# The last column pair of the last layer in three runs of tokens, the final 128 tokens normalised as rows

## The edit

The 520 tokens of the last column pair are taken in three runs: tokens 260 to 519 (part 0), 128 to 259 (part 1) and 0 to 127 (part 2). Parts 0 and 1 are normalised and joined as columns, as before. Row blocks 3, 4 (the 8 sample tokens), 2 and 1 are turned between chunks of the products of part 2. For part 2 the residual `hT` of block 0 is turned into rows and copied to `yr` early; ScalarE multiplies `y` of these tokens by the norm weight; the weighted tiles are turned into rows unscaled, tile 7 after the last product. Their squares are summed over partitions with `acc` and `sq` as weights and ones as 8 moving columns, which gives one number per token on its partition. ScalarE takes the root of 128x1, VectorE the reciprocal, and one instruction for each half of the columns multiplies the turned rows by it and adds the residual's rows. `keep_awake` in this stage is gone.

```diff
+    PARTS = [slice(HALF, T), slice(P, HALF), slice(0, P)]
+    LAST_BANKS = [(0, 1), (2, 6), (4, 5)]
+    SUM_BANKS = {"mix": (0, 4), "down": (7, 7, 7)}
+    ROW_BANKS = {"h0": (3, 5), 3: (0, 1), 4: (3, 2), 2: (0, 1), 1: (3, 6), 0: (2, 4)}
...
 @@ SyncE
-            for t in range(2):
-                sp.wait_ge(act_kept, 2 * t + 2)
-                sp.dma_start(c.dram["y_prompt"][0, t * P:(t + 1) * P, :], yr[:, t, :]).then_inc(y_written, 16)
+            for i, t in enumerate((3, 4, 2, 1)):
+                sp.wait_ge(act_kept, 2 * i + 4)
+                dst = c.dram["y_prompt"][0, t * P:(t + 1) * P, :] if t < QT else c.dram["y_sample"][:, 0, :]
+                sp.dma_start(dst, yr[0:rows_of(t), t, :]).then_inc(y_written, 16)
             for kk in range(2):
+                sp.wait_ge(rows_done, kk + 1)
                 half = slice(kk * NG, (kk + 1) * NG)
...
+                sp.dma_start(c.dram["y_prompt"][0, 0:P, half], yr[:, 0, half]).then_inc(y_written, 16)
 @@ TensorE
             for m in range(2):
                 for chunk in range(NCHUNK):
-                    for k in range(CK):
-                        last_product(1, m, chunk, k)
+                    last_products(1, m, chunk)
                     if m == 0 and chunk == 0:
-                        sum_squares("down", 0, MF + MF - 2)
-                    if m == 1 and chunk == 1:
-                        pe.wait_ge(joined["down"], KD)
-                        turn_rows(0)
-                    if m == 1 and chunk == 2:
-                        pe.wait_ge(last_kept, 2)
-                        turn_rows(1)
-            sum_squares("down", 1, 2 * MF)
-            pe.wait_ge(act_kept, 4)
-            keep_awake(c, 3, 12)
-            for kk in range(2):
-                for k in range(4):
-                    pe.wait_ge(joined["down"], KD + kk * 4 + k + 1)
-                    for t in (2, 3, 4):
-                        mm = turn(t, kk, k)
...
+                        sum_part(0, 2 * LAST + 2)
+                    if m == 0 and chunk == 2:
+                        turn_rows(c.hT, ROW_BANKS["h0"], 0)
+            for chunk in range(NCHUNK):
+                last_products(2, 0, chunk)
+                if chunk == 0:
+                    pe.wait_ge(rooted["down"], 1)
+                    sum_part(1, 2 * LAST + 4)
+                if chunk == 1:
+                    pe.wait_ge(joined["down"], KD)
+                    turn_rows(c.hT, ROW_BANKS[3], 3)
+                if chunk == 2:
+                    pe.wait_ge(act_kept, 2)
+                    pe.wait_ge(last_kept, 3)
+                    turn_rows(c.hT, ROW_BANKS[4], 4)
+            for chunk in range(NCHUNK):
+                last_products(2, 1, chunk)
+                if chunk == 1:
+                    pe.wait_ge(joined["down"], 2 * KD)
+                    pe.wait_ge(act_kept, 4)
+                    turn_rows(c.hT, ROW_BANKS[2], 2)
+                if chunk == 2:
+                    pe.wait_ge(act_kept, 6)
+                    pe.wait_ge(last_kept, 4)
+                    turn_rows(c.hT, ROW_BANKS[1], 1)
+                    pe.wait_ge(y_gained, LAST)
+                    for tile in range(4):
+                        mm = turn(y, ROW_BANKS[0][0], 0, tile)
+                    mm.then_inc(y_turned, 1)
+                    pe.wait_ge(last_kept, 5)
+                    for tile in range(4, KD - 1):
+                        turn(y, ROW_BANKS[0][1], 0, tile)
+            total = ps[:, SUM_BANKS["down"][2], 0:NB]
+            pe.wait_ge(rooted["down"], 2)
+            nc.tensor.matmul(total, acc[:, 0, 0:P], c.ones[:, 0:NB], start=True, stop=False)
+            pe.wait_ge(squared["down"], 2 * LAST + 5)
+            nc.tensor.matmul(total, sq[:, 0, 0:P], c.ones[:, 0:NB], start=False, stop=False)
+            pe.wait_ge(squared["down"], 2 * LAST + 6)
+            nc.tensor.matmul(total, sq[:, 1, 0:P], c.ones[:, 0:NB], start=False, stop=True).then_inc(summed["down"], 1)
+            pe.wait_ge(last_kept, 6)
+            turn(y, ROW_BANKS[0][1], 0, KD - 1).then_inc(y_turned, 1)
 @@ ScalarE
+            act.wait_ge(squared["down"], 2 * LAST)
+            for tile in range(LAST):
+                nc.scalar.mul(y[:, tile, 0:P], y[:, tile, 0:P], gain(3, tile)).then_inc(y_gained, 1)
+            root_down(0)
+            keep_rows(0, 0, ROW_BANKS["h0"])
+            for m in range(2):
+                keep_last(1, m)
+            root_down(1)
+            keep_rows(2, 3, ROW_BANKS[3])
+            keep_rows(4, 4, ROW_BANKS[4])
+            keep_gained(0)
+            keep_rows(6, 2, ROW_BANKS[2])
+            keep_rows(8, 1, ROW_BANKS[1])
+            keep_gained(1)
+            act.wait_ge(summed["down"], 3)
+            nc.scalar.activation(rs[:, 0, 0:1], ps[:, SUM_BANKS["down"][2], 0:1], ACT.Sqrt, bias=c.eps[:]).then_inc(rooted["down"], 1)
 @@ VectorE
+            for part in range(2):
+                for m in range(2):
+                    add_last(part, m)
+                join_last(part)
+            dve.wait_ge(rooted["down"], 3)
+            ve.reciprocal(rs[:, 0, 0:1], rs[:, 0, 0:1]).then_inc(recip["down"], 1)
+            dve.wait_ge(recip["down"], 3)
+            dve.wait_ge(act_kept, 2)
+            for kk in range(2):
+                half = slice(kk * NG, (kk + 1) * NG)
+                dve.wait_ge(y_turned, 11 + kk)
+                ve.scalar_tensor_tensor(yr[:, 0, half], ps[:, ROW_BANKS[0][kk], :], rs[:, 0, 0:1], yr[:, 0, half],
+                                        ALU.mult, ALU.add).then_inc(rows_done, 1)
```

More of the change, by code:

```diff
@@ L851, in stage_glu_mlp, with tokens, width @@
         c.sem(f"{name}_{s}") for s in ("h_squared", "h_added", "h_summed", "h_rooted", "h_recip"))
-    y_turned, act_kept, dve_kept, y_written = (c.sem(f"{name}_y_{s}") for s in ("turned", "kept_act", "kept_dve", "written"))
+    y_turned, act_kept, rows_done, y_gained, y_written = (c.sem(f"{name}_y_{s}") for s in ("turned", "kept_act", "rows_done", "gained", "written"))
     def cols(h):
         return slice(h * HALF, (h + 1) * HALF)
+    def tokens(buf, which):
+        return buf[:].rearrange("p h t -> p (h t)")[:, which]
+    def width(part):
+        return PARTS[part].stop - PARTS[part].start
     def gain(which, k):
@@ L876, in stage_glu_mlp @@
     B1, B2, B7, B6, B4, B5, B3 = 0, 1, 2, 6, 4, 5, 3
-    LAST_BANKS = {(0, 0): 0, (0, 1): 1, (1, 0): 2, (1, 1): 6}
-    SUM_BANKS = {"mix": (0, 4), "down": (7, 4)}
-    Y_BANKS = [(3, 5), (0, 1), (3, 5), (0, 1), (7, 2)]
+    PARTS = [slice(HALF, T), slice(P, HALF), slice(0, P)]
+    LAST_BANKS = [(0, 1), (2, 6), (4, 5)]
+    SUM_BANKS = {"mix": (0, 4), "down": (7, 7, 7)}
+    ROW_BANKS = {"h0": (3, 5), 3: (0, 1), 4: (3, 2), 2: (0, 1), 1: (3, 6), 0: (2, 4)}
     def up_slot(q):
@@ L917, in _ @@
                 sp.dma_start(wt[:, :, at:at + 2 * P], down_w[:, chunk * CK:(chunk + 1) * CK, r * 2 * P:(r + 1) * 2 * P]).then_inc(d_landed[d % 4], 16)
-            for t in range(2):
-                sp.wait_ge(act_kept, 2 * t + 2)
-                sp.dma_start(c.dram["y_prompt"][0, t * P:(t + 1) * P, :], yr[:, t, :]).then_inc(y_written, 16)
+            for i, t in enumerate((3, 4, 2, 1)):
+                sp.wait_ge(act_kept, 2 * i + 4)
+                dst = c.dram["y_prompt"][0, t * P:(t + 1) * P, :] if t < QT else c.dram["y_sample"][:, 0, :]
+                sp.dma_start(dst, yr[0:rows_of(t), t, :]).then_inc(y_written, 16)
             for kk in range(2):
+                sp.wait_ge(rows_done, kk + 1)
                 half = slice(kk * NG, (kk + 1) * NG)
-                for t in (2, 3, 4):
[L924 to L932, removed]
+                sp.dma_start(c.dram["y_prompt"][0, 0:P, half], yr[:, 0, half]).then_inc(y_written, 16)
+            sp.wait_ge(y_written, 16 * 6)
         @block.tensor
@@ L1074, in _, with last_products, sum_part, turn @@
                 part(B3, lambda k: s[:, 3, k], lambda k: hid[:, k0 + KC + k, cols(1)], fresh, ends, step_done)
-            def last_product(h, m, chunk, k):
+            def last_products(part, m, chunk):
                 wt, lo, hi = down_slot(STEPS + chunk)
                 at = (lo, hi)[m]
[L1079 to L1082, removed]
-                    mm.then_inc(last_filled, 1)
-            def turn(t, kk, k):
+                for k in range(CK):
+                    kk = chunk * CK + k
+                    mm = nc.tensor.matmul(ps[:, LAST_BANKS[part][m], 0:width(part)], wt[:, k, at:at + P], hid[:, kk, PARTS[part]],
+                                          start=(kk == 0), stop=(kk == KF - 1))
+                if chunk == NCHUNK - 1:
+                    mm.then_inc(last_filled, 1)
+            def sum_part(part, n):
+                pe.wait_ge(added["down"], n)
+                nc.tensor.matmul(ps[:, SUM_BANKS["down"][part], 0:width(part)], c.ones[:], tokens(acc, PARTS[part]),
+                                 start=True, stop=True).then_inc(summed["down"], 1)
+            def turn(src, bank, t, tile):
                 n = rows_of(t)
```

(60 more changed lines are left out.)

## The program it belongs to

```python
def rms_norm(x, g):
    y = xf * lax.rsqrt(jnp.mean(xf * xf, axis=-1, keepdims=True) + EPS)
    return (y * g.astype(jnp.float32)).astype(x.dtype)

def sq_relu_mlp(x, w1, w2):
    h = jax.nn.relu(x @ w1)
    return (h * h) @ w2
...
    hp = hp + rms_norm(sq_relu_mlp(rms_norm(hp, g[2]), mlp_w1[i], mlp_w2[i]), g[3])
    hs = hs + rms_norm(sq_relu_mlp(rms_norm(hs, g[2]), mlp_w1[i], mlp_w2[i]), g[3])
```

## Baseline

| | |
|---|---|
| measured time, median of 3 | 1540.44 us |
| lowest and highest | 1536.71 and 1542.99 us |
| the profiled execution's own time | 1543.49 us |
| its span | 1541.8 us |
| mean granted TensorE clock | 0.983 |
| PE busy | 1485.5 us (96%) |
| DVE busy | 875.2 us (57%) |
| ACT busy | 419.5 us (27%) |
| chain that ended last, by line | L964 21%, L948 5%, L1080 4% |
| last product of the kernel (L1080) ends, by the chain | 1526.34 us |

### Profiler output for the unedited kernel

One profiled execution on the slowest core, in us unless ns is written; L12 is line 12 of the kernel. 1 busy time (PEld: TensorE's weight loads), 2 busy tenths in 40 slices (PEclk: granted clock), 3 DMA queues, 4 the chain that ended last, 5 costly groups with the idle time before them and its releaser, 6 DMA issues. The chain is left out here.

```text
span 1541.8 us, 25565 instructions
## 1 busy us (share of the span) xinstructions
PE 1485.5 (96%) x9579; PEld 1228.8 (80%) x9579; DVE 875.2 (57%) x1924; ACT 419.5 (27%) x1064; POOL 353.9 (23%) x478
## 2 busy tenths in 40 slices
PE   8999999888898999999999999899999999999998
PEld 7878899555465788888888888688888888888886
DVE  2654344677653877555567743681385556776413
ACT  3011243677730162333300000433341111000001
POOL 0000300365552319995000008180000000000000
PEclk9999799899999999999999999999999999999999
DMA  8445471311188624544344320613131322322201
GB/s 270 131 108 139 147 211 57 95 37 49 49 289 301 155 82 155 193 156 165 113 147 139 124 89 0 273 57 118 55 109 56 110 76 88 110 82 82 82 28 56
DMA packets 143053, 184.33 MB, mean 120 GB/s; under 512 B 31323, under 2 KB 101667, under 8 KB 141907
## 3 DMA queue, kind: packets, MB, share of 16 engines
q1 hardware_dynamic: 139794, 174.31, 34.6%
q0 software_dynamic: 3136, 8.39, 1.6%
HBM read 163.42 MB, written 29.69 MB: 125 GB/s over the span
## 5 line engine op out<-in xcount | busy, mean ns | idle before, releaser
L2487 POOL TENSOR_SCALAR att_p<-att_p,att_tot,gates 128x512 f32<-128x512 f32 (+3 forms) x128 | 79.4, 632 | 67.9 <-DVE att_tot L2409 67.9
L294 PE MATMUL psum<-xT,l_w 128*128 128x260 f32 x384 | 87.2, 388 | 5.2 <-ACT nsa_y L493 3.2
L294 PEld LDWEIGHTS psum<-xT,l_w 128*128 128x128 f32 x384 | 73.9, 193 | 17.5 <-ACT nsa_y L493 3.6
L948 PE MATMUL psum<-xT,l_w 128*128 128x260 f32 x384 | 85.2, 383 | 1.6 <-PEq L113 1.6
L948 PEld LDWEIGHTS psum<-xT,l_w 128*128 128x128 f32 x384 | 72.8, 190 | 12.9 <-issue 1.8
L2060 PE MATMUL psum<-cmp_xt,cmp_w 64*128 64x256 f32 (+2 forms) x640 | 79.8, 393 | 0.4 <-DVE cmp_xt L1984 0.4
L964 PE MATMUL psum<-l_up_t,l_w_sums 128*128 128x260 f32 x336 | 78.2, 382 | 0.0
L2402 DVE CUSTOM_DVE_ANT_0 att_p<-psum,causal 128x512 f32<-128x512 f32 (+3 forms) x128 | 57.5, 487 | 35.9 <-PE psum L2248 35.3
L2457 ACT ACTIVATE att_p<-att_p,att_low 128x512 f32<-128x512 f32 (+3 forms) x128 | 70.8, 556 | 4.6 <-DVE att_low L2402 4.1
L964 PEld LDWEIGHTS psum<-l_up_t,l_w_sums 128*128 128x128 f32 x336 | 63.8, 190 | 9.8
L2060 PEld LDWEIGHTS psum<-cmp_xt,cmp_w 64*128 64x128 f32 x640 | 68.4, 216 | 0.5 <-DVE cmp_xt L1984 0.5
(11 more groups left out here) (566 smaller groups left out, 3188.3 us busy)
## 6 DMA issues: line engine op xcount, KB each, us to landing
l_w<-in_mlp_w SPq DMA_DIRECT2D x16, 2048.0 KB, 8.1
l_w<-in_mlp_w SPq DMA_DIRECT2D x32, 1024.0 KB, 5.1
proj_w<-in_nsa_w_in SPq DMA_DIRECT2D x4, 2048.0 KB, 10.1
cmp_raw<-in_cache_kv_cmp SPq DMA_DIRECT2D x24, 256.0 KB, 3.0
xT<-in_cache_kv_cmp SPq DMA_DIRECT2D x24, 256.0 KB, 3.0
sa_more<-in_cache_kv_sel POOLq DMA_DIRECT2D x44, 128.0 KB, 6.0
sa_more<-in_cache_kv_sel SPq DMA_DIRECT2D x34, 128.0 KB, 7.7
hT<-in_cache_kv_cmp SPq DMA_DIRECT2D x16, 256.0 KB, 3.0
```

What stands on the lines that cost most here:

```text
L294: mm = nc.tensor.matmul(ps[:, n % 8, 0:HALF], w[s][:, k, m * P:(m + 1) * P], src[:, kk, cols(h)], start=(kk == 0), stop=(kk == last))
L948: mm = nc.tensor.matmul(ps[:, n % 8, 0:HALF], w[s][:, k, m * P:(m + 1) * P], src[:, kk, cols(h)], start=(kk == 0), stop=(kk == last))
L2487: ve.tensor_scalar(pr[:, n % PR, par, 0:w], pr[:, n % PR, par, 0:w], tot[:, n % PR, par:par + 1], c.gates[:, i, gate:gate + 1], ALU.mult, ...
```

## Timing with the edit

The kernel needs nearly the same time, 0.35% less.

| | median | runs | lowest to highest |
|---|---|---|---|
| kernel before | 1542.60 us | 6 | 1536.71 to 1545.71 |
| changed kernel | 1536.04 us | 6 | 1530.84 to 1539.29 |

The ratio is 0.9965, 95% interval 0.995 to 0.9981: the kernel is 0.35% faster. Of 1542.6 us that is 5.4 us, and the interval reaches from 2.9 to 7.7 us. The quotient of the two medians alone would be 0.9957, inside the same interval. The measured 1536.04 us lie inside the predicted range of 1532.0 to 1539.5 us.

The account below looks back on a forecast made before the run. TensorE's stream of products was taken to bound the time until the last product, then a serial tail. 8.9 us saved less 4.5 gave 4.4 us gain, or about 5; predicted 1535.8 us, range 1532.0 to 1539.5 us.

Parts of the forecast that it names:

- The size of the tail: Behind the last product: the serial tail of 15.4 us becomes 6.5 us, 8.9 us shorter.
- 2.8 us of work: Behind the last product: square 0.3, sum 0.5, root and reciprocal 0.4, two row instructions about 0.69 each, gaps 0.2 us.
- 3.7 us from the end of the last computation to the end of the span: End of the span: the time after the last copy's end at 1538.11 us in the kernel before, predicted to stay.
- what came back: TensorE's stream ahead of the last product: added transposes, one more sum and narrower products cost 4.5 us of the gain.
- 31 more transposes: Ahead of the last product: 47 transposes instead of 16, at 0.11 to 0.13 us each, 3.7 us more.
- The prediction's other figure: Whole kernel: a gain of about 5 us instead of 4.4 us when some transposes hide their loads better.
- The additional sum of 132 columns: TensorE's stream ahead of the last product: one more sum of 132 columns, costing 0.2 us.
- The 64 products of 260 columns: TensorE's stream: they become 128 of 132 or 128 columns; 256 records take 28.7 instead of 28.1 us, 0.6 us more.
- The net of both sides: Whole kernel: 8.9 us off the tail less 4.5 us added to the stream, a gain of 4.4 us.
- The rival that did not come: TensorE's 256 narrow records: unhidden weight loads, about 0.16 us each, add 12 us, about 1548 us; slower by over 0.5%: 0.04.
- nothing holds TensorE inside the stream: TensorE's stream: no wait, since VectorE has joined part 1 several microseconds before its rows are turned.

## Looking back

### Why the prediction was right, and which of its terms were off

**Main cause.** The gain is the serial work behind the last product. It fell from 15.4 to 5.8 us, and 4.2 us of the 9.6 us came back as more work of TensorE ahead of the last product; 5.4 us remain, 0.35% of the time, the measured ratio of 0.9965. Before, 260 tokens went through a reciprocal of 1.78 us and eight joined tiles of 0.74 us each; the last of their transposes, copies and stores followed the last join. The timeline of the kernel before, behind its last product:

```profile
1528.52 1.78 DVE L1257 RECIPROCAL l_rs<-l_rs 128x260 f32<-128x260 f32 x1 [1.31 <-ACT l_rs L1161]
1530.33 0.89 DVE L1271 SCALAR_TENSOR_TENSOR glu_y<-glu_y,g_cols,l_rs 128x260 f32<-128x260 f32 x2
...
1535.58 0.77 DVE L1276 TENSOR_TENSOR hT<-hT,glu_y 128x260 f32<-128x260 f32 x2
...
1537.21 1.05 ACT L1231 COPY l_y_rows<-psum 128x512 f32<-128x512 f32 x2 [1.44 <-PE psum L1087]
...
1537.82 0.81 SPq L931 DMA_DIRECT2D out_y_prompt<-l_y_rows  x2
```

In the changed kernel one number per token sits on the token's own partition: root and reciprocal take 0.26 and 0.16 us, and two instructions, 1.41 us together, finish 128 tokens. The groups of the changed kernel show both ways side by side (busy us, mean ns | idle before):

```profile
L1357 DVE SCALAR_TENSOR_TENSOR glu_y<-glu_y,g_cols,l_rs 128x260 f32<-128x260 f32 x8 | 3.8, 481 | 0.0
...
L1351 DVE RECIPROCAL l_rs<-l_rs 128x260 f32<-128x260 f32 x1 | 1.8, 1778 | 1.9 <-ACT l_rs L1197 1.9
L1523 DVE SCALAR_TENSOR_TENSOR l_y_rows<-psum,l_rs,l_y_rows 128x512 f32<-128x512 f32 x2 | 1.4, 746 | 0.0
...
L1351 DVE RECIPROCAL l_rs<-l_rs 128x132 f32<-128x132 f32 x1 | 1.0, 978 | 1.8 <-ACT l_rs L1197 1.8
...
L1517 DVE RECIPROCAL l_rs<-l_rs 128x1 f32<-128x1 f32 x1 | 0.2, 163 | 12.5 <-ACT l_rs L1287 12.5
```

**The row path brings more than the third run of tokens.** With the three runs of tokens alone, the last 128 still normalised as columns, the tail was 10.6 us, the stream and tail together 2.2 us shorter than before, and the kernel measured 0.9997 of before (0.9982 to 1.0012). With the row path alone, for a last run of 256 tokens, the tail was 7.7 us, both together 3.6 us shorter with an allowance for 4 tokens that changed places, and the kernel measured 0.9977 (0.9963 to 0.9991). Together they give 5.4 us, somewhat less than 2.2 and 3.6: the row path saves 3.1 us on 128 tokens (43.45 to 40.31 us of stream and tail) and 3.6 us on 256. These splits are of one execution each. The times alone show that the row path gains and that the three runs alone do not bring the whole gain; they do not tell the three runs alone from the kernel before (1.000 lies in that interval), nor the row path alone from the whole change (0.9965 lies in that interval).

**The size of the tail.** The prediction put 6.5 us behind the last product: 2.8 us of work and 3.7 us from the end of the last computation to the end of the span. The work was sized well, 2.66 us (1531.77 to 1534.43 us). The 3.7 us were the term that missed; it measured 3.2 us. They had been read from one copy's end, 1538.11 us, in the kernel before, where three stores became ready within a microsecond and stood in line on SyncE. What stays is the time behind the last issue: the last of them ended at 1539.03 us of 1541.8 us before and at 1534.79 us of 1537.6 us in the changed kernel, 2.8 us each time, and 2.8 to 2.9 us in the three further kernels that were run.

**The size of what came back.** Forecast 4.5 us, measured 4.2 us. The prediction charged 31 more transposes ahead of the last product at 0.12 us, 3.7 us; eight take 0.87 us in the chain, 0.109 us each, so 3.4 us. The chain of the kernel before has the same price already, where the prediction had gone by the 1.04 us that the eight records last from the first start to the last end:

```profile
1517.56 0.87 PE psum L1087 x8
```

That they are paid in full was tested: with three of four transposes left out in the five turns of residual rows ahead of the last product, the stream was 3.27 us shorter for 30 of them. The prediction's other figure, about 5 us when some transposes hide their loads better, was nearer to the result, but the cheaper transposes are 0.3 us of the difference and the stores the larger part. The additional sum of 132 columns took 0.23 us, forecast 0.2. The 64 products of 260 columns as 128 of 132 and 128 columns were to cost 0.6 us, and did: the records stand 0.112 us apart (96 in 10.79 us, 48 in 5.36 us), so 256 take 28.7 us against 28.05 us.

The net of both sides was forecast at 4.4 us and came to 5.4 us; 0.7 us of that difference lie in the tail, most of it the stores, and 0.3 us in the stream, all of it the price of a transpose. The measured ratio cannot tell 4.4 from 5.4 us, since its interval reaches from 2.9 to 7.7 us; the terms are compared by the traces.

That the forecast time of 1535.8 us came within 0.3 us of the measured 1536.04 us is partly luck. It was counted from 1540.44 us, the median of three runs of the kernel before; over six runs that median is 1542.60 us, and the gain was larger than the forecast one as well.

**The rival that did not come.** Slower by some 8 us would have needed narrow records 0.16 us apart, with weight loads that do not hide. They stood 0.112 us apart, with 132 and with 128 moving columns. Fewer moving columns do not bring the records closer: in the kernel with the row path alone, the sums of squares have the same 128x128 weights and 8 moving columns, and four of their records again took 0.45 us (starts at 1528.09 and 1528.54 us), 0.112 us each. The Trainium skill, page "TensorE: Matmul & The Clock Gate", section "LDWEIGHTS (loading the stationary operand)", puts a weight load at the number of its columns over 1.2, in ns, which gives an estimate of 107 ns for 128 columns. The spacing of 0.112 us is close to that; the load records themselves last 0.19 us and overlap. So the runs of 132 and 128 tokens already stand at this spacing, and by the sums a narrower run would cost as much per record; no product with fewer tokens was run.

**Waits.** The forecast that nothing holds TensorE inside the stream was right: its chain from 1499.49 to 1531.74 us has no gap, and VectorE had joined the second run of tokens at 1520.3 us, 5 us before its rows were turned.

### What to carry to other kernels

Split the end of a kernel at the last product of its bottleneck engine, and count both sides: what leaves the serial tail is won, what it adds to the gapless stream ahead of it is lost at full price. A norm whose factor is per token is cheap in the tail when tokens lie on partitions (one number each) and dear when they lie along the free dimension, so let the last run of tokens take the row form, with its residual turned early and its norm weight applied before the factor is known. Price the stores at the end from the last issue, not from the last computation, when several stores become ready together.

### What the hardware showed

- VectorE's reciprocal over 128 partitions grows with the columns: 1.778 us for 260, 0.978 for 132, 0.952 for 128 and 0.163 for 1. The row path takes it out of the tail nearly whole. The one with 128 columns is from the kernel with the three runs alone, the others are from the changed kernel.
- A transpose's record in the stream of the changed kernel lasts 0.27 to 0.28 us, but each costs 0.109 us there. The page "TensorE: Matmul & The Clock Gate" of the Trainium skill, section "Part 4: PE-mode transpose", states about 275 ns for a transpose inside a kernel. The duration of the records here agrees; what a transpose adds to a stream is less, the 0.109 us of the chain.
- A transpose to 8 rows costs as much as one to 128: the eight of the sample tokens took 0.87 us in the chain, like the others. Their weight loads have 8 columns in place of 128, and their moving columns are 128 as in the others.
- With 128x128 weights in float32, records with 8, 128 and 132 moving columns all start 0.112 us apart in an unbroken stream; with 260 they are 0.219 us apart (80 in 17.53 us, in the chain of the kernel before).
